# Four planes of expert three loaded ahead of the expert loop, one of them into the sample's rows

## The chip, the core and the metric

The kernel runs on one core of a Trainium2 chip. The metric is device time in microseconds (us) for one launch; several runs were made and their median is given. Engines are named as in the profile: PE is the matmul engine TensorE (PEld its weight loads), DVE is VectorE, ACT is ScalarE, POOL is GpSimd, and SP is the queue that issues most DMA transfers.

## What is computed

One inference step of a one-layer encoder trunk, for 512 prompt tokens and 32 sample tokens of width 1024. The part that matters here is the mixture of experts behind the attention and its residual, and what follows it:

```python
x = x + jnp.dot(merged, w_out)
x = x + moe_ffn(rmsnorm(x, g_ffn), w_group, b_group, w_router, b_router, w_up, w_gate, w_down)
gate = jax.nn.sigmoid(jnp.dot(rmsnorm(x, g_ple), w_ple_gate))
return x + gate * jnp.dot(p_i, w_ple)
# then, over all rows: y = rmsnorm(x, g_final)
# moe_ffn: each token goes to the best of 4 groups and the best 2 of its 8 experts;
# an expert block is  jnp.dot(jax.nn.silu(jnp.dot(xb, w_gate[e])) * jnp.dot(xb, w_up[e]), w_down[e])
```

There are 32 experts. Each has `w_gate` and `w_up` of 1024 x 512 and `w_down` of 512 x 1024, in float32, 2 MB each, so 6 MB an expert.

## The kernel before

The program has no scheduler: each engine's instructions are written in order, and engines wait for each other on semaphores. On chip a partition has room for the rows `x_nat` (5 tiles of 128 rows, the fifth with the 32 sample rows), the work areas `hT` and `xf`, the constant `g_fin` (the final gain, spread over all partitions), and one large `arena`, addressed in KB by `at(kb, ...)`.

Ahead of the expert loop comes the router stage. For each row tile, in the order `ROUTE` = 0, 4, 1, 2, 3, PE multiplies with `w_out` (`out_quarter`), DVE adds the rows into `x_nat`, ACT squares them, scales them to normed rows in `xf` (`scale`, line 1778) and stores those to the DRAM tensor `normed_rows` (line 1780, semaphores `xn_stored` for tiles 0 to 3 and `sample_stored` for tile 4), and PE and DVE work out where each token goes. Then POOL gathers rows from `normed_rows` for each pair of experts (`gather`, line 887, semaphores `xs_in`), PE turns them (`rows_turned`, line 1363), and the loop begins. While PE waits for the first gather it runs a few matmuls that serve nothing but its clock (`keep_busy`, line 1353).

In the loop two experts make a pair. For each expert PE does `gate_up` (line 1373, 32 matmuls of 512 columns that read `w_gate` and `w_up` side by side), turns the hidden rows (line 1387), and does `down` (line 1398, 16 matmuls); ACT and DVE stand between those steps, and POOL scatters the result to the DRAM tensor `expert_rows` (line 891).

The weights of an expert lie in one of three places for `w_gate` and `w_up` (`w_gu`, at 32.5, 0 and 80 KB of the arena, expert e in place e mod 3) and in one of four for `w_down` (`w_dn`; the fourth is the first four tiles of `x_nat`, and only expert 3 uses it). Semaphores `gu_in[k]` and `dn_in[k]` count what has landed. A place of `w_gu` is split in planes: 8 planes c for each of the two matrices, each 128 x 512 elements. SP issues all weight loads in one row of instructions (helper `load`, line 556). Experts 0, 1 and 2 and the `w_down` of expert 3 are loaded ahead of the loop as soon as the areas below them are free: that of expert 0 whole, those of 1 and 2 by planes (`load_planes`), in an order that follows the router stage's use of the arena, and partly behind `sp.wait_ge(xs_in[0], 16)`, that is, after the first gather has landed. From expert 3 on, `next_gate_up(k, e)` waits until PE has done `gate_up` of expert e - 3 (`gu_done`) and loads both matrices whole, and `next_down` waits for `dn_done` in the same way:

```python
        def next_gate_up(k, e):
            sp.wait_ge(gu_done, e - (PLACES - 1))
            load_gu(k, e)
```

With the last experts SP also asks for what the end needs: `p_prompt`, `w_ple`, the first half of `w_ple_gate` and the normed rows of the four prompt tiles, which come back into `x_nat`. After the last `down` and its scatter SP loads each tile's expert results (`arena<-expert_rows`, into `yg`), tile 0 first. DVE adds them with the weights `wts` (`add_experts`, line 2466). Since the normed rows are the rows times their rstd (`nrm[:, 5:9]`), `wts` has been multiplied with it, and the columns `UNIT` of `nrm` hold its inverse, with which ACT and DVE scale back later (`unit`, `third_rstd`, line 2473, `fourth`). The sample's rows were never overwritten in `x_nat`, so for tile 4 none of this is done. At the very end DVE multiplies with `g_fin` (`finish`, line 2516).

## Time and profile before

| | us |
|---|---|
| median of 3 runs | 1022.1 |
| lowest and highest | 1021.7, 1022.69 |
| profiled execution, its own time | 1020.0 |
| its span, first to last instruction | 1017.9 |
| PE busy | 911.9 |
| DVE, ACT, POOL busy | 379.0, 258.3, 141.3 |
| DMA | 265.88 MB, mean 261 GB/s |

The profile is of one execution. Times in it run from the first instruction. The span falls into attention and projections (to about 380 us), the router stage (to about 466 us), the expert loop (to about 931 us) and the end. A time to landing runs from the issue of a transfer by its queue until its semaphore has its last increment. The granted clock is given as a share of 2.4 GHz; 0.50 is 1.2 GHz.

### The profile page before, as it was taken

Reading aid. Unit: us, or ns where it says so; the run is one execution under the profiler, and the core shown is the slowest. Engines: PE = TensorE matmul, PEld = TensorE weight load, DVE = VectorE, ACT = ScalarE, POOL = GpSimd, SP = SyncE. Lnnn points to the kernel's source line nnn. Section 1 sums busy time; section 2 is a strip of 40 time slices with the busy share of each in tenths; the row PEclk is TensorE's granted clock in tenths of the full one; section 3 lists DMA queues with packets and bytes.
Section 4 is the critical chain, followed back from the end, with each engine's and each line's share of the span. In section 5 each row is a group of like instructions: output and inputs, shape, how many; then the busy total and the mean of one; then the engine's idle time right before and its main releaser. Section 6 shows DMA issues by size and latency. Waiting matters only on the chain.

```text
span 1017.9 us, 14245 instructions
## 1 busy us (share of the span) xinstructions
PE 911.9 (90%) x5747; PEld 585.0 (57%) x5750; DVE 379.0 (37%) x973; ACT 258.3 (25%) x525; POOL 141.3 (14%) x146
## 2 busy tenths in 40 slices
PE   7999999989999999989999988788887787888996
PEld 7969995557999997973333322222232222334775
DVE  4279998754233354362111110100110101113696
ACT  6354328664231342231000000000000000002542
POOL 2705432122110000001111101001101011000000
PEclk9999999999999999998999999999999999999998
DMA  8860602005734406487999999999999999997601
GB/s 268 115 162 1 208 1 63 1 2 164 220 77 110 119 2 269 150 311 298 423 423 428 426 429 425 426 427 426 427 425 427 426 427 427 428 422 317 259 22 68
DMA packets 61096, 265.88 MB, mean 261 GB/s; under 512 B 11118, under 2 KB 36094, under 8 KB 47312
## 3 DMA queue, kind: packets, MB, share of 16 engines
q1 hardware_dynamic: 55120, 253.08, 65.1%
q0 software_dynamic: 5296, 9.79, 2.7%
q10 hardware_dynamic: 624, 2.23, 0.6%
q8 instruction: 39, 0.64, 0.3%
q14 instruction: 17, 0.14, 0.0%
HBM read 256.09 MB, written 16.85 MB: 268 GB/s over the span
## 4 chain that ended last, share of the span: by engine, by line
PE 61%; DMA 29%; DVE 4%; issue 3%; ACT 2%; SPq 1%; POOL 0%; DVEq 0%; POOLq 0%; ACTq 0%
DMA arena<-in_w_up 26%; PE ps L1205 14%; PE ps L1373 12%; PE ps L1060 5%; PE ps L1238 4%; PE ps L1526 4%; PE ps L1398 4%; PE ps L1006 3%; PE ps L981 2%; PE ps L1150 2%; PE ps L1129 1%; PE ps L1099 1%; PE ps L943 1%; PE ps L1267 1%; PE ps L936 1%
## 5 line engine op out<-in xcount | busy, mean ns | idle before, releaser
L1373 PE MATMUL ps<-arena,hT 128*64 128x512 f32 x960 | 231.7, 635 | 37.9 <-DMA arena<-in_w_up 37.8
L1373 PEld LDWEIGHTS ps<-arena,hT 128*64 128x64 f32 x960 | 70.1, 139 | 196.6 <-issue 146.9
L2342 DVE TENSOR_TENSOR xf<-xf,ps 128x256 f32<-128x256 f32 x32 | 13.5, 421 | 398.1 <-ACT xf L1819 375.5
L1205 PE MATMUL ps<-arena_merge,arena_merge 128*128 128x256 f32 x624 | 99.7, 287 | 0.0
L891 POOL DMA_INDIRECT expert_rows<-xf,arena x32 | 32.0, 1001 | 422.9 <-ACT xf L1823 396.9
L1398 PE MATMUL ps<-arena,xf 128*64 128x512 f32 x336 | 76.7, 597 | 14.8 <-DVE xf L2345 13.4
L1205 PEld LDWEIGHTS ps<-arena_merge,arena_merge 128*128 128x128 f32 x624 | 87.5, 188 | 0.0
L1205 PE MATMUL ps<-xf_merge,arena_merge 128*128 128x256 f32 x480 | 82.0, 288 | 0.0
L1819 ACT ACTIVATE xf<-ps 128x256 f32<-128x256 f32 x30 | 11.5, 384 | 255.0 <-PE ps L1373 255.0
L1205 PEld LDWEIGHTS ps<-xf_merge,arena_merge 128*128 128x128 f32 x480 | 69.3, 188 | 0.0
L1823 ACT ACTIVATE xf<-ps 128x512 f32<-128x512 f32 x30 | 17.9, 597 | 160.9 <-PE ps L1398 160.9
L1398 PEld LDWEIGHTS ps<-arena,xf 128*64 128x64 f32 x336 | 25.7, 136 | 51.3 <-issue 48.5
L1238 PE MATMUL ps<-arena_merge,arena_merge 128*128 128x256 f32 x304 | 49.0, 286 | 1.2 <-DVE arena_merge L2176 1.0
L1526 PE MATMUL ps<-arena_gate,arena_gate 128*128 128x512 f32 x192 | 44.3, 391 | 1.3 <-DVE arena_gate L2484 0.8
L1238 PEld LDWEIGHTS ps<-arena_merge,arena_merge 128*128 128x128 f32 x304 | 42.9, 191 | 2.5 <-DVE arena_merge L2176 2.0
L2176 DVE TENSOR_TENSOR arena_merge<-arena,arena_merge 128x256 fp32r<-128x256 f32 (+2 forms) x34 | 39.9, 1226 | 9.0 <-ACT arena_merge L1590 9.0
L1060 PE MATMUL ps<-xf_merge,arena_front 128*128 128x272 f32 x256 | 43.2, 289 | 0.0
L1590 ACT ACTIVATE arena_merge<-arena 128x256 fp32r<-128x256 f32 (+3 forms) x43 | 37.1, 919 | 21.3 <-DMA arena<-in_w_branch_a 10.4
L1398 PE MATMUL ps<-hT,xf 128*64 128x512 f32 x160 | 36.5, 598 | 5.2 <-DVE xf L2345 5.2
L1526 PEld LDWEIGHTS ps<-arena_gate,arena_gate 128*128 128x128 f32 x192 | 35.8, 188 | 9.2 <-ACT arena L1861 1.0
L1060 PEld LDWEIGHTS ps<-xf_merge,arena_front 128*128 128x128 f32 x256 | 36.2, 189 | 0.2
L1687 ACT ACTIVATE arena<-arena,stat 128x257 f32<-128x257 f32 (+7 forms) x57 | 29.6, 520 | 4.0 <-DVE stat L2094 4.0
(323 smaller groups left out, 1306.2 us busy)
## 6 DMA issues: line engine op xcount, KB each, us to landing
arena<-in_w_gate SPq DMA_DIRECT2D x30, 2048.0 KB, 30.5
arena<-in_w_up SPq DMA_DIRECT2D x30, 2048.0 KB, 37.3
arena<-in_w_down SPq DMA_DIRECT2D x11, 2048.0 KB, 36.0
arena<-in_w_down SPq DMA_DIRECT2D x20, 1024.0 KB, 30.9
hT<-in_w_down SPq DMA_DIRECT2D x10, 2048.0 KB, 36.5
arena<-in_w_in SPq DMA_DIRECT2D x10, 1024.0 KB, 6.5
arena<-in_w_in SPq DMA_DIRECT2D x3, 2048.0 KB, 11.1
arena<-in_w_gate SPq DMA_DIRECT2D x8, 512.0 KB, 9.0
```

The source lines that it names most:

```text
L891: pool.indirect_dma_start(ys, bass.IndirectOffsetOnAxis(ap=of, axis=0), src, None, bounds_check=row_bound, oob_is_err=False).then_inc(s, 16)
L981: mm = pe.matmul(w[:, a * 512:a * 512 + HALF], rounded(st, "front"), rounded(mv[:, c, a * HALF:(a + 1) * HALF]), start=c == 0 and k == 0, ...
L1006: mm = pe.matmul(ps[0:ROWS[t], 6 + slot, 0:256], rounded(st[:, c, tok(t)]), rounded(mv[:, c, :], "front"), start=c == 0 and k == 0, stop=c ...
L1060: mm = pe.matmul(w[:, a * 512:a * 512 + HALF], rounded(st, "front"), rounded(mv[:, c, a * HALF:(a + 1) * HALF]), start=c == 0 and k == 0, ...
L1205: mm = pe.matmul(w[:, 2 * lo_t:lo_t + hi_t], rounded(st[:, c, cols]), rounded(mv[:, c, lo_t:hi_t]), start=c == 0 and k == 0, stop=c == pla ...
L1238: mm = pe.matmul(w[:, q * QW:(q + 1) * QW], rounded(st[t // 2][:, t % 2, m, :]), rounded(mv[:, m, :]), start=m == 0 and k == 0, stop=m == ...
L1373: mm = pe.matmul(ps[g * BLK:(g + 1) * BLK, 2 + s, :], xsT[:, c, col:col + BLK], expert_columns(k, slice(0, 2), c, g), start=c == 0, stop=c ...
L1398: mm = pe.matmul(ps[g * BLK:(g + 1) * BLK, 6 + s, :], hidT[s][:, c % 2, c // 2 * BLK:(c // 2 + 1) * BLK], dn_at(k, c)[:, g * 512:(g + 1) * ...
L1526: mm = pe.matmul(w[:, cols], rounded(st[:, c, :], "gate"), rounded(mv[:, c, cols], "gate"), start=c == 0 and k == 0, stop=c == KD - 1 and ...
L1590: return act.activation(rounded(dst, stage), src, ACT.Copy)
L1687: act.activation(v, v, ACT.Exp, bias=stat[:, 0, g, j:j + 1], scale=-1.0, accum_out=stat[:, 1, g, j:j + 1]).then_inc(exp_done, 1)
L2176: return dve.tensor_tensor(rounded(v, stage), v, rounded(hi, stage).bitcast(F32), ALU.subtract)
```

## The change

Expert 3 gets four of its eight planes, of both `w_gate` and `w_up`, ahead of the loop, in four "rooms": room 0 is `g_fin`, room 1 is the sample's tile of `x_nat`, room 2 is 4 KB of the arena at 64.5 KB, and room 3 is 2 KB at 68.5 and 2 KB at 112 KB. Rooms 2 and 3 take in what was work space of the router, so five small router tiles move to 78.5 KB (`late`). SP loads rooms 0 and 1 after `load_dn_over_rows(1)`, and rooms 2 and 3 as the last of the early loads. After the first `gate_up` it loads only planes 4 to 7 of expert 3, and `gate_up` of expert 3 reads planes 0 to 3 from the rooms (`rooms`, `every_other`, with the counts of `gu_count`).

Three early loads are also taken out from behind the wait for the first gather: planes 4 to 7 of expert 1's `w_up` and planes 2 and 3 of expert 2's `w_gate` now wait for `xn_stored` only, which the stores of the four prompt tiles' normed rows raise.

Since `g_fin` and the sample's rows are overwritten, `g_final` is loaded at the end instead of at the start, and the sample's normed rows come back from `normed_rows` like those of the prompt. So DVE scales `wts` and makes the inverse for tile 4 too, `third_rstd(0)` gets one more operation, and `fourth(4)` scales while it adds. `keep_busy` reads `ident` in place of `g_fin`.

```diff
--- before.py
+++ after.py
@@ -74,7 +74,7 @@
 BODY = 3
 BODIES = (PAIRS - 1) // BODY
 assert BODIES * BODY == PAIRS - 1 and 2 * BODY % PLACES == 0
-CONSTS = 8
+CONSTS = 7
 SLICES = 4
 
 
@@ -386,7 +386,7 @@
         assert rt_at[lo] <= int(hi * 256)
         return at(first / 256, dims, dt)
 
-    work, keep = (65, 69.25), (130.25, 131.25)
+    work, keep, late = (65, 69.25), (130.25, 131.25), (78.5, 80)
     x_turned = [hb[:, 4 * D:5 * D].rearrange("p (c t) -> p c t", c=KD), xf[:, 4, :].rearrange("p (c t) -> p c t", c=KD),
                 at(78.5, [KD, NS])]
     turned_in = {0: x_turned[0], 1: x_turned[0], 2: x_turned[1], 3: x_turned[0], 4: x_turned[2]}
@@ -400,15 +400,27 @@
     rt_el, rt_t1, rt_t2 = rt(work, [EXPERTS + 8]), rt(work, [EXPERTS + 8]), rt(work, [EXPERTS + 8])
     rt_free, rt_pen = rt(work, [8 + GROUPS]), rt(work, [GROUPS])
     place_hot = rt(work, [2, 2, BLK])
-    rt_thr, rt_step, rt_cnt = rt(work, [PER]), rt(work, [OVER]), rt(work, [EXPERTS])
-    rt_cmp = rt(work, [EXPERTS, PER])
-    rt_over = rt(work, [1])
+    rt_cmp = rt(late, [EXPERTS, PER])
+    rt_thr, rt_step, rt_cnt = rt(late, [PER]), rt(late, [OVER]), rt(late, [EXPERTS])
+    rt_over = rt(late, [1])
     picks = at(69.25, [TILES, EXPERTS], BF16)
     rt_ti = at(69.75, [EXPERTS]).bitcast(I32)
 
     w_gu = [at(32.5, [2, KD, DE]), at(0, [2, KD, DE]), at(80, [2, KD, DE])]
     w_dn = [[at(114.25, [4, D])], [hb[:, 0:4 * D].rearrange("p (c n) -> p c n", c=4)], [at(70.5, [2, D]), at(131.25, [2, D])]]
     w_dn.append([x_nat[:, c:c + 1, :] for c in range(4)])
+
+    def apart(kb, step):
+
+        v = at(kb, [DE])
+        return bass.AP(tensor=v.tensor, offset=v.offset, ap=[v.ap[0], [int(step * 256), 2], [1, DE]])
+
+    ROOMS = [v.rearrange("p (m n) -> p m n", m=2) for v in (g_fin[:, :], x_nat[:, 4, :])] + [at(64.5, [2, DE]), apart(68.5, 112 - 68.5)]
+    ROOM_LOADS = 2 * len(ROOMS)
+
+    def gu_count(e, k, use):
+
+        return use * 32 + (32 * SLICES - 32 if k else 16 * ROOM_LOADS if e >= PLACES else 0)
 
     def dn_place(e):
 
@@ -581,7 +593,6 @@
         load(w_rt[:, :, GROUPS:], A['w_router'][0].rearrange("(p c) n -> p c n", c=KD), consts_in)
         load(b_rt[:, 0:GROUPS], A['b_group'].to_broadcast([P, GROUPS]), consts_in)
         load(b_rt[:, GROUPS:], A['b_router'].to_broadcast([P, EXPERTS]), consts_in)
-        load(g_fin[:, :], A['g_final'].unsqueeze(0).to_broadcast([P, D]), consts_in)
         load(sink_in[:, :], A['attn_sink'].to_broadcast([P, HEADS]), consts_in)
         load_gain(1, consts_in)
         load_gain(2, consts_in)
@@ -658,6 +669,15 @@
 
         load_dn_over_rows(0)
         load_dn_over_rows(1)
+
+        def load_room(c):
+
+            for m in range(2):
+                load(ROOMS[c][:, m], A[('w_gate', 'w_up')[m]][0, PLACES].rearrange("(p c) n -> p c n", c=KD)[:, c], gu_in[0])
+
+        sp.wait_ge(gu_in[0], 32)
+        load_room(0)
+        load_room(1)
         sp.wait_ge(rows_full, 4)
         load_planes(2, 0, 0, 2)
         load_planes(2, 1, 1, 3)
@@ -671,15 +691,20 @@
         load_planes(1, 1, 0, 2)
         load_planes(1, 1, 2, 4)
         sp.wait_ge(rows_full, TILES)
+        sp.wait_ge(xn_stored, 16 * 4)
+        load_planes(1, 1, 4, 6)
+        load_planes(1, 1, 6, 8)
+        load_planes(2, 0, 2, 4)
         sp.wait_ge(xs_in[0], 16)
         load_planes(2, 1, 5, 8)
-        load_planes(1, 1, 4, 6)
-        load_planes(1, 1, 6, 8)
-        for c in range(2, KD, 2):
+        for c in range(4, KD, 2):
             load_planes(2, 0, c, c + 2)
         load_planes(2, 1, 0, 1)
         load_planes(2, 1, 3, 5)
         load_dn_over_rows(3)
+        sp.wait_ge(rt_exp_in, 1)
+        load_room(2)
+        load_room(3)
 
         def next_gate_up(k, e):
 
@@ -692,10 +717,13 @@
             load_dn(k, e)
 
         LOOP = 2 * BODY
-        for e in range(PLACES, PLACES + LOOP):
+        sp.wait_ge(gu_done, 1)
+        for m in range(2):
+            load(w_gu[0][:, m, len(ROOMS):], A[('w_gate', 'w_up')[m]][0, PLACES].rearrange(
+                "(p c) n -> p c n", c=KD)[:, len(ROOMS):], gu_in[0])
+        for e in range(PLACES + 1, PLACES + LOOP):
             next_gate_up(e % PLACES, e)
-            if e > PLACES:
-                next_down(dn_place(e), e)
+            next_down(dn_place(e), e)
         with sp.Fori(0, BODIES - 2) as i:
             for e in range(PLACES + LOOP, PLACES + 2 * LOOP):
                 next_gate_up(e % PLACES, i * LOOP + e)
@@ -723,6 +751,9 @@
         load(w_pg[:, 0:KD // 2], w_pg_d[:, 0:KD // 2], w_pg_in[0])
         sp.wait_ge(xn_stored, 16 * 4)
         load(x_nat[:, 0:4, :], xn_d[0:NP].rearrange("(t p) n -> p t n", p=P), x_in[0])
+        sp.wait_ge(sample_stored, 16)
+        load(x_nat[0:NS, 4, :], xn_d[NP:NT], x_in[0])
+        load(g_fin[:, :], A['g_final'].unsqueeze(0).to_broadcast([P, D]), consts_in)
 
         sp.wait_ge(dn_done, EXPERTS)
         sp.wait_ge(slots_ready, 1)
@@ -1350,7 +1381,7 @@
 
         def keep_busy(n):
             for _ in range(n):
-                pe.matmul(ps[:, 2, :], ident[:, :], g_fin[:, 0:512], start=True, stop=True)
+                pe.matmul(ps[:, 2, :], ident[:, :], ident[:, :].unsqueeze(1).to_broadcast([P, 4, P]), start=True, stop=True)
 
         keep_busy(3)
         pe.wait_ge(index_ready, 3)
@@ -1363,15 +1394,20 @@
                 mm = pe.transpose(w[:, c, :], xs[k][:, c:D:KD], ident[:, :])
             return mm
 
+        def every_other(w, g):
+
+            return w.rearrange("p m (q g j) -> p m q g j", g=2, j=2)[:, :, :, g, :]
+
         def expert_columns(k, m, c, g):
 
-            return w_gu[k][:, m, c, :].rearrange("p m (q g j) -> p m q g j", g=2, j=2)[:, :, :, g, :]
-
-        def gate_up(s, k, col):
+            return every_other(w_gu[k][:, m, c, :], g)
+
+        def gate_up(s, k, col, rooms=[]):
             for c in range(KD):
                 for g in range(2):
                     mm = pe.matmul(ps[g * BLK:(g + 1) * BLK, 2 + s, :], xsT[:, c, col:col + BLK],
-                                   expert_columns(k, slice(0, 2), c, g), start=c == 0, stop=c == KD - 1)
+                                   every_other(rooms[c], g) if c < len(rooms) else expert_columns(k, slice(0, 2), c, g),
+                                   start=c == 0, stop=c == KD - 1)
             return mm
 
         def half_of_expert(k, s, m, bank, col):
@@ -1407,8 +1443,8 @@
                 k, use, d = e % PLACES, i * (2 * BODY // PLACES) + (e // PLACES + 1), dn_place(e)
                 if s == 0:
                     pe.wait_ge(xsT_ready, p + 1)
-                pe.wait_ge(gu_in[k], use * 32 + (32 * SLICES - 32 if k else 0))
-                gate_up(s, k, s * BLK).then_inc(gu_done, 1)
+                pe.wait_ge(gu_in[k], gu_count(e, k, use))
+                gate_up(s, k, s * BLK, ROOMS if body == 0 and e == PLACES else []).then_inc(gu_done, 1)
                 if s == 0:
                     pe.wait_ge(xs_in[(j + 1) % 3], i * 16 + 16 * ((body * BODY + j + 1) // 3 + 1))
                     rows_turned((j + 1) % 3).then_inc(xsT_full, 1)
@@ -1433,7 +1469,7 @@
         pe.wait_ge(xsT_ready, p + 1)
         pe.wait_ge(gate_in[0], 16)
         half_of_expert(k, 0, 0, 1, 0).then_inc(gate_done, 1)
-        pe.wait_ge(gu_in[k], use * 32 + (32 * SLICES - 32 if k else 0) - 16)
+        pe.wait_ge(gu_in[k], gu_count(EXPERTS - 2, k, use) - 16)
         half_of_expert(k, 0, 1, 2, 256).then_inc(gu_done, 1)
         pe.wait_ge(hid_ready, p * 2 + 1)
         turn_hidden(0).then_inc(hidT_full, 1)
@@ -1446,7 +1482,7 @@
         k, use = (EXPERTS - 1) % PLACES, (EXPERTS - 1) // PLACES + 1
         pe.wait_ge(gate_in[1], 16)
         half_of_expert(k, 1, 0, 0, 0).then_inc(gate_done, 1)
-        pe.wait_ge(gu_in[k], use * 32 + (32 * SLICES - 32 if k else 0) - 16)
+        pe.wait_ge(gu_in[k], gu_count(EXPERTS - 1, k, use) - 16)
         half_of_expert(k, 1, 1, 3, 256).then_inc(gu_done, 1)
         pe.wait_ge(rows_in, 32 + 32)
         for c in range(2):
@@ -1868,7 +1904,7 @@
 
         def unit(t):
 
-            return nrm[:, UNIT + t:UNIT + t + 1] if t < TILES - 1 else 1.0
+            return nrm[0:ROWS[t], UNIT + t:UNIT + t + 1]
 
         def third_squares(i):
             t = LAST_ORDER[i]
@@ -2383,7 +2419,9 @@
         link(dve.reciprocal(wts[:, :, 0:1], rt_sum))
         link(dve.tensor_tensor(wts[:, :, 1:2], wts[:, :, 0:1], rt_e21, ALU.mult))
         link(dve.tensor_tensor(wts[:, 0:4, :], wts[:, 0:4, :], nrm[:, 5:9].unsqueeze(2).to_broadcast([P, 4, 2]), ALU.mult))
+        dve.tensor_scalar(wts[0:NS, 4, :], wts[0:NS, 4, :], nrm[0:NS, 9:10], None, ALU.mult)
         dve.reciprocal(nrm[:, UNIT:UNIT + 4], nrm[:, 5:9])
+        dve.reciprocal(nrm[0:NS, UNIT + 4:UNIT + 5], nrm[0:NS, 9:10])
         with dve.Fori(0, BODIES) as i:
             for j in range(BODY):
                 pair(i, j, True)
@@ -2461,7 +2499,7 @@
             r = ROWS[t]
             x = x_nat[0:r, t, :]
             if t == 0:
-                dve.wait_ge(x_in[0], 32)
+                dve.wait_ge(x_in[0], 48)
             dve.wait_ge(gathered[t], 16)
             link(dve.scalar_tensor_tensor(x, yg[t][0:r, 0, :], wts[0:r, t, 0:1], x, ALU.mult, ALU.add))
             dve.scalar_tensor_tensor(x, yg[t][0:r, 1, :], wts[0:r, t, 1:2], x, ALU.mult, ALU.add).then_inc(x3_ready, 1)
@@ -2472,6 +2510,7 @@
             lo, hi = ((0, 1), None, (1, 3), None, (3, 4))[i]
             link(dve.tensor_tensor(v[:, 0:hi - lo], v[:, 0:hi - lo], nrm[:, UNIT + lo:UNIT + hi], ALU.mult))
             if i == 0:
+                link(dve.tensor_tensor(v[0:NS, 1:2], v[0:NS, 1:2], nrm[0:NS, UNIT + 4:UNIT + 5], ALU.mult))
                 for q in range(4):
                     ins = dve.tensor_copy(nrm[32 * q:32 * q + NS, 15:16], v[0:NS, 1:2])
                 ins.then_inc(x3_rstd, 1)
@@ -2506,11 +2545,14 @@
                 for q in range(4):
                     ins = dve.tensor_copy(yo[t][0:NS, q * QW:(q + 1) * QW], sgl[t][32 * q:32 * q + NS, 0:QW])
                 link(ins)
-                dve.tensor_tensor(x_nat[0:NS, t, :], x_nat[0:NS, t, :], yo[t][0:NS, :], ALU.add).then_inc(x4_ready, 1)
+                dve.scalar_tensor_tensor(x_nat[0:NS, t, :], x_nat[0:NS, t, :], nrm[0:NS, UNIT + t:UNIT + t + 1], yo[t][0:NS, :],
+                                         ALU.mult, ALU.add).then_inc(x4_ready, 1)
 
         def finish(i):
             t = LAST_ORDER[i]
             r = ROWS[t]
+            if i == 0:
+                dve.wait_ge(consts_in, 16 * (CONSTS + 1))
             dve.wait_ge(x4_squares, i + 1)
             v = rstd(r, i)
             dve.scalar_tensor_tensor(yo[t][0:r, :], x_nat[0:r, t, :], v, g_fin[0:r, :], ALU.mult, ALU.mult)\
```

On SP, ahead of the loop. The first names are the area written and the tensor read; `128x1024` is two planes, `128x4096` a whole matrix, `128x512` one plane. Before, from the first `w_up` planes of expert 1 to the first load of expert 4:

```order
L556 DMA arena<-in_w_up 128x1024 x2
L556 DMA arena<-in_w_up 128x1536
L556 DMA arena<-in_w_up 128x1024 x2
L556 DMA arena<-in_w_gate 128x1024 x3
L556 DMA arena<-in_w_up 128x512
L556 DMA arena<-in_w_up 128x1024
L556 DMA x_nat<-in_w_down 128x1024
L556 DMA arena<-in_w_gate 128x4096
L556 DMA arena<-in_w_up 128x4096
L556 DMA arena<-in_w_gate 128x4096
```

After, the same place, up to the first of the two shortened loads of expert 3:

```order
L568 DMA arena<-in_w_up 128x1024 x4
L568 DMA arena<-in_w_gate 128x1024
L568 DMA arena<-in_w_up 128x1536
L568 DMA arena<-in_w_gate 128x1024 x2
L568 DMA arena<-in_w_up 128x512
L568 DMA arena<-in_w_up 128x1024
L568 DMA x_nat<-in_w_down 128x1024
L568 DMA arena<-in_w_gate 128x512
L568 DMA arena<-in_w_up 128x512
L568 DMA arena<-in_w_gate 128x512
L568 DMA arena<-in_w_up 128x512
L568 DMA arena<-in_w_gate 128x2048
```

The row of `w_up` loads has grown from two to four and one `w_gate` load stands behind it, all ahead of the 1536 column load (which waits for the first gather); four loads of one plane follow the last `x_nat` load, and expert 3's loads have half the columns.

On SP, behind the last experts, before:

```order
L556 DMA hT<-in_p_prompt 128x4x256
L556 DMA hT<-in_p_sample 32x256
L556 DMA arena<-in_w_down 128x4096
L556 DMA hT<-in_w_ple 128x2x1024
L556 DMA arena<-in_w_ple_gate 128x4096
L556 DMA x_nat<-normed_rows 128x4x1024
L729 TENSOR_LOAD over_i
```

After:

```order
L568 DMA hT<-in_p_prompt 128x4x256
L568 DMA hT<-in_p_sample 32x256
L568 DMA arena<-in_w_down 128x4096
L568 DMA hT<-in_w_ple 128x2x1024
L568 DMA arena<-in_w_ple_gate 128x4096
L568 DMA x_nat<-normed_rows 128x4x1024
L568 DMA x_nat<-normed_rows 32x1024
L568 DMA g_fin<-in_g_final 128x1024
L760 TENSOR_LOAD over_i
```

Two loads have joined behind that of the normed rows: the sample's rows and the final gain.

On DVE, in `third_rstd(0)` and behind it, before (`nrm` holds the row statistics):

```order
L1971 SCALAR_TENSOR_TENSOR nrm<-nrm 128x2
L2473 TENSOR_TENSOR nrm<-nrm 128x1
L2476 COPY nrm<-nrm 32x1 x4
L2466 SCALAR_TENSOR_TENSOR x_nat<-arena,wts,x_nat 128x1024
L2467 SCALAR_TENSOR_TENSOR x_nat<-arena,wts,x_nat 128x1024
```

After:

```order
L2007 SCALAR_TENSOR_TENSOR nrm<-nrm 128x2
L2511 TENSOR_TENSOR nrm<-nrm 128x1
L2513 TENSOR_TENSOR nrm<-nrm 32x1
L2515 COPY nrm<-nrm 32x1 x4
L2504 SCALAR_TENSOR_TENSOR x_nat<-arena,wts,x_nat 128x1024
L2505 SCALAR_TENSOR_TENSOR x_nat<-arena,wts,x_nat 128x1024
```

One operation on the 32 sample rows has come in ahead of the four copies.

## Rows read from the trace of the kernel before

**Rows 1.** The page's 40 slices of 25.4 us: mean DMA share, in tenths.

```profile
DMA  8860602005734406487999999999999999997601
```

**Rows 2.** Stretches: us, busy of each engine, granted clock, DMA share, GB/s.

```profile
457.00:462.00 5.00, 3.92 (x15) 2.19 (x14) 3.04 (x18) 1.60 (x3) 1.46 (x2) 0.50 0.00 2
...
464.80:474.40 9.60, 9.43 (x43) 3.45 (x44) 2.24 (x8) 0.00 (x0) 0.00 (x0) 1.00 0.92 321
474.40:481.20 6.80, 6.28 (x34) 2.84 (x36) 0.84 (x2) 0.98 (x2) 0.00 (x0) 1.00 1.04 427
481.20:487.20 6.00, 5.99 (x28) 1.66 (x24) 0.00 (x0) 0.00 (x0) 1.04 (x1) 1.00 1.02 431
...
605.00:620.00 15.00, 11.81 (x50) 4.56 (x50) 0.85 (x2) 0.98 (x2) 0.99 (x1) 0.89 1.01 424
...
600.00:900.00 300.00, 243.43 (x1052) 84.45 (x1050) 26.26 (x47) 18.65 (x38) 27.19 (x27) 0.97 1.01 426
...
934.00:941.30 7.30, 5.13 (x23) 3.93 (x22) 5.04 (x5) 3.70 (x4) 1.24 (x1) 1.00 0.34 135
```

**Rows 3.** The chain that ended last, in order: start, us, what.

```profile
460.24 4.52 DMA xf<-normed_rows,arena
...
479.99 7.23 PE ps L1373 x32
...
577.90 35.69 DMA arena<-in_w_up
613.63 9.05 PE ps L1373 x32
...
941.31 5.18 DMA arena<-expert_rows
```

**Rows 4.** Timeline of SP's issues: start, us, what, count.

```profile
418.03 11.31 SPq L556 DMA_DIRECT2D x_nat<-in_w_down  x2
431.84 0.33 SPq L556 DMA_DIRECT2D arena<-in_w_gate  x1
...
474.79 0.43 SPq L556 DMA_DIRECT2D arena<-in_w_up  x1
487.24 0.33 SPq L556 DMA_DIRECT2D arena<-in_w_gate  x1
...
492.85 0.33 SPq L556 DMA_DIRECT2D arena<-in_w_down  x1
...
917.74 3.11 SPq L556 DMA_DIRECT2D x_nat<-normed_rows  x1
```

**Rows 5.** Single issues at 382.27, 431.84, 474.79, 487.24: size, us to landing.

```profile
arena<-in_w_gate SPq DMA_DIRECT2D x1, 2048.0 KB, 8.3
...
arena<-in_w_gate SPq DMA_DIRECT2D x1, 512.0 KB, 3.6
...
arena<-in_w_up SPq DMA_DIRECT2D x1, 2048.0 KB, 16.7
...
arena<-in_w_gate SPq DMA_DIRECT2D x1, 2048.0 KB, 9.2
```

**Rows 6.** Last store and its landing, PE's first turn, gathers of 463.14 and 495.04.

```profile
454.28 0.33 ACTq L1780 DMA_DIRECT2D normed_rows<-xf  x1
...
normed_rows<-xf ACTq DMA_DIRECT2D x1, 512.0 KB, 3.6
...
464.89 1.12 PE L1363 MATMUL ps<-ident,xf 128*128 128x128 f32 x8 [0.35 <-DMA xf<-normed_rows,arena]
...
xf<-normed_rows,arena POOLq DMA_INDIRECT x1, 4.4
...
xf<-normed_rows,arena POOLq DMA_INDIRECT x1, 13.5
```

**Rows 7.** Landing of `x_nat`'s load issued at 917.74; VectorE's operation beside the new one.

```profile
x_nat<-normed_rows SPq DMA_DIRECT2D x1, 2048.0 KB, 25.5
...
967.75 0.16 DVE L2473 TENSOR_TENSOR nrm<-nrm 128x1 f32<-128x1 f32 x1
```

## The prediction

> **What bounds the kernel now.** I read the page's 40 slices first. Up to about 380 us TensorE works without a break and the DMA engines are mostly idle; from about 470 us to about 925 us the DMA row stands at nine tenths [rows 1]. That stretch is the expert loop. The table of stretches says the same in numbers: from 600 to 900 us the DMA share is 1.01 at 426 GB/s, while TensorE works 243 of 300 us [rows 2]. The chain of waits changes sides with it: up to 577 us it runs through TensorE's matmuls, from there through the `w_up` loads [rows 3]. So the loop's end is set by how many bytes are moved after its start, at 426 GB/s, plus any time in which the DMA engines stand empty. That is the quantity to follow.
>
> The start of the loop is different. Experts 0, 1 and 2 are loaded ahead, TensorE works at its own pace (7.2 us for a `gate_up`, some 12.5 us between the two issues just named), and SP may ask for expert 3 only after the first `gate_up` (its `w_up` is issued at 474.79) and for expert 4 only after the second (487.24) [rows 3, 4].
>
> **The planes that move.** A plane is 128 x 512 x 4 bytes, 0.262 MB; a load of two planes is 0.524 MB and takes 1.23 us of stream at 426 GB/s. Three things change.
>
> (1) Rooms 0 and 1, 1.05 MB, are issued behind the row load that ends at 429.34. SP's next load comes at 431.84 [rows 4]; four issues at some 0.4 us fit between, and the stream has holes later on, since that next load lands in 3.6 us, what an almost empty queue gives [rows 5]. Cost nothing. Cover: 2.5 us of work in those holes; without it the `w_down` of expert 1 would land up to 2.5 us later, long before its use.
>
> (2) Three loads, 1.57 MB, no longer wait for the first gather of rows but for the stores of the normed rows. The last store is issued at 454.28 and lands 3.6 us later, at 457.9 [rows 6]. The stretch 457 to 462 moves 2 GB/s [rows 2], so they fill a hole.
>
> (3) Rooms 2 and 3, 1.05 MB, come at the end of the early loads, and expert 3 then needs 2.10 MB in place of 4.19 MB.
>
> Together the bytes moved after 464.8 fall by 1.57 - 1.05 + 2.10 = 2.62 MB, which is 6.15 us of stream. That is the full promise.
>
> **Why most of it is lost.** Before, expert 3's `w_up` lands at 474.79 + 16.7 = 491.5 [rows 4, 5]. There is no hole ahead of it: the share is 1.04 and 1.02 in the stretches from 474.4 on [rows 2]. At 487.24, when expert 4 is asked for, 4.3 us of work are still in the queue. I take 6.15 us out of the stream in front of that point. Expert 3's last byte then lands at 485.3, and the queue is empty two microseconds before SP may issue again. Nothing in the change lets TensorE reach the second `gate_up` sooner: it starts on time behind `down` and takes 7.23 us [rows 3]. SP's order puts nothing else in between.
>
> So the gain is not 6.15 us but the difference in expert 4's landing. Before, its `w_gate` landed at 487.24 + 9.2 = 496.4. In an empty queue the same load took 8.3 us (at 382.27) [rows 5], which gives 495.5, a gain of 0.9 us. The other end: a load of 512 KB in an almost empty queue takes 3.6 us, 2.4 more than its bytes; 2.4 + 4.9 us for 2.10 MB gives 494.5, a gain of 1.9 us. I take 0.9, because that row is the same transfer, and keep 1.9 for the range. From there on the DMA stream has no further hole: expert 4's `w_down` is asked for at 492.85, before its `w_gate` has landed.
>
> The Trainium skill, "DMA: Bandwidth & Descriptors", section "Anatomy of one DMA", fits a DMA as 2.0 us plus its bytes at 436 GB/s. For 2.10 MB that is an estimate of 6.8 us; expert 4 would land at 494.0, the gain would be 2.4 us and the whole forecast 1.5 us lower. The row of 8.3 us in this trace speaks against so cheap a restart.
>
> **What it costs at the loop's start.** The three loads of (2) are issued from 457.9 and need 2.4 us and then 3.7 us of stream, so they run to about 464.0. The first gather of rows is issued at 460.24, lands 4.52 us later, and TensorE waits 0.35 us for it [rows 3, 6]. They now share the engines for up to 1.5 us. Upper bound: the gather gets nothing until they are through, 1.5 us. Lower bound: 0, since the third gather met SP's loads from 464.82 on and still landed in 4.4 us. That a gather issued at 495.04 took 13.5 us, under a long queue, shows that such collisions are real [rows 6]. I take 0.6 us. Every issue of SP that is gated by `gu_done` moves with it, so with the queue empty at expert 4 it counts in full.
>
> **What it costs at the end.** `g_final` (0.524 MB) and the sample's rows (0.131 MB) now stand in SP's queue behind the 2 MB of `x_nat`, 1.54 us of stream, ahead of the first load of expert results. `x_nat` landed at 917.74 + 25.5 = 943.2 and the results, issued at 941.31, at 946.5 [rows 3, 4, 7]. From 934 to 941.3 the mean share is only 0.34 [rows 2], so most engines take the new bytes in idle time; only the late ones pass them on. Bounds 0 and 1.5 us; I take 0.5, nearer to zero because 3.3 us lie between the two landings.
> VectorE gets one more linked operation on the sample's rstd, in the chain between the two big gates. Its neighbour takes 0.16 us [rows 7]; with the gap behind it, +0.2 us. The two small operations ahead of the loop lie beside the first `gate_up`, where VectorE works 2.24 of 9.6 us [rows 2], and the sample's scaled addition replaces an addition of the same size; without that cover they would cost 0.4 us. The early load of `g_final` leaves a queue in front of which TensorE waits for no DMA: nothing.
>
> **Sum.** -0.9 + 0.6 + 0.5 + 0.2 = +0.4 us. The profiled execution took 1020.0 us (span 1017.9 us), 2.1 us under the median of 1022.1 us; against its own time the sum gives 1020.4 us, against the median 1022.5 us. With the ends of the bounds: -1.9 + 0.2 = -1.7 and -0.9 + 1.5 + 1.5 + 0.2 = +2.3 us.
>
> **The rivals.**
> A, the forecast: the stream runs dry before expert 4 and gives nearly all back. 1022.5 us, chance 0.60.
> B, a cheap restart: the queue starts again after 2.4 us of fixed cost and neither collision is felt, -1.9 + 0.2: 1020.4 us. For it: it has been empty for only two microseconds, not for thirty as at 382 us. Against: the row of 8.3 us. With a restart of 2.0 us, as the Trainium skill's page has it, it comes out just beyond 0.2% faster. Chance 0.15, half of it on either side of that border.
> C, all moved bytes count: -6.15 + 0.6 + 0.5 + 0.2 = -4.8, 1017.3 us. It needs expert 4's loads to be in the queue before the stream ends, by about 483 us. For it speaks only that the DMA row shows no idle slice there today; against it the 487.24 of SP's issue. Chance 0.10.
> D, slower: the gather comes over a microsecond late just as the clock recovers. The granted clock is 0.50 from 457 to 462 and back at 1.00 in the next stretch but one, after TensorE has worked from 459 us on [rows 2]. In 605 to 620 us, where TensorE idled some 3 us, the mean clock is 0.89 and a `gate_up` takes 9.05 us, 1.8 more than 7.23 [rows 2, 3]. The same in the first `gate_up`, with nearly the full collision: -0.9 + 1.3 + 1.8 + 0.5 + 0.2 = +2.9, 1025.0 us. It decides from an idle time of somewhere above 1 us ahead of the first turn of rows. Against it: 0.35 us is all that is seen now. Chance 0.15.
>
> **Numbers.** About 0.2% (2 us) is what can be told from no change. Faster by more: C and half of B, 0.18. Slower by more: most of D and the upper edge of A, 0.18. Within: 0.64. The range runs from 1019.6 (B with the cheapest restart) to 1025.2 (D); C, and a sum of all bad ends, are left out.
>
> **What would show it.** In the changed profile: three loads issued near 458 us; expert 3's `w_up` load, now 1 MB, landed near 485 to 486 us; a hole of DMA share between that and about 489 us, with SP's issue for expert 4 still near 487 to 488 us; its `w_gate` landed only about 1 us earlier than 496.4; everything in the loop shifted by that and no more. Wrong would be: no hole there (C), a first `gate_up` over 8 us at a lower clock (D), or the results of tile 0 landing much over 5.2 us after their issue (the tail's cost too small).

## The result: slower by 0.38%, outside the range

| | before | after |
|---|---|---|
| median of 17 runs | 1021.85 us | 1025.63 us (1024.03 to 1029.38) |
| ratio | | 1.0038, 95% interval 1.0030 to 1.0047 |
| profiled execution, its span | 1020.0 us, 1017.9 us | 1025.4 us, 1023.4 us |

1022.5 us was forecast, 1019.6 to 1025.2 was the range, and "slower by over 0.2%" had a chance of 0.18. The change costs 3.8 us. I follow the profile after in the order of the prediction.

**The stream at the loop's start.** The stretches of the kernel after, columns as in [rows 2]:

```profile
457.00:462.00 5.00, 4.21 (x13) 2.29 (x14) 2.81 (x17) 1.60 (x3) 1.79 (x2) 0.50 0.69 238
462.00:465.30 3.30, 1.22 (x4) 0.27 (x2) 0.00 (x0) 0.00 (x0) 1.48 (x2) 1.00 0.92 328
465.30:468.60 3.30, 3.30 (x10) 1.96 (x10) 1.98 (x6) 0.00 (x0) 0.00 (x0) 0.52 0.88 263
...
483.00:487.00 4.00, 4.00 (x20) 1.25 (x18) 0.00 (x0) 0.00 (x0) 1.04 (x1) 1.00 0.26 99
487.00:489.10 2.10, 2.05 (x10) 0.42 (x6) 0.00 (x0) 0.00 (x1) 0.00 (x0) 1.00 0.00 0
...
600.00:900.00 300.00, 244.08 (x1050) 84.46 (x1048) 26.24 (x47) 18.62 (x38) 28.25 (x28) 0.96 1.01 426
```

The same in the kernel before, for the second stretch and the last two of the start:

```profile
462.00:465.30 3.30, 2.95 (x7) 0.89 (x7) 0.00 (x0) 0.00 (x0) 1.83 (x2) 0.60 0.71 200
...
483.00:487.00 4.00, 4.00 (x20) 1.08 (x16) 0.00 (x0) 0.00 (x0) 0.00 (x0) 1.00 1.00 423
487.00:489.10 2.10, 0.70 (x4) 0.32 (x2) 0.84 (x3) 0.38 (x1) 0.00 (x0) 1.00 1.10 449
```

The stretch that moved 2 GB/s [rows 2] now moves 238, and the hole that was forecast is there: 99 GB/s from 483 to 487 us, nothing from there to 489.1. The expert loop behind it runs at 426 GB/s as before.

**SP's issues** of the kernel after (columns as in [rows 4]), then three of its landings (columns as in [rows 5]; issued at 476.65, 489.09 and 924.96):

```profile
476.28 0.33 SPq L568 DMA_DIRECT2D arena<-in_w_gate  x1
476.65 0.43 SPq L568 DMA_DIRECT2D arena<-in_w_up  x1
489.09 0.33 SPq L568 DMA_DIRECT2D arena<-in_w_gate  x1
...
920.55 4.04 SPq L568 DMA_DIRECT2D x_nat<-normed_rows  x2
924.96 1.56 SPq L568 DMA_DIRECT2D g_fin<-in_g_final  x1
```

```profile
arena<-in_w_up SPq DMA_DIRECT2D x1, 1024.0 KB, 9.6
...
arena<-in_w_gate SPq DMA_DIRECT2D x1, 2048.0 KB, 8.2
...
g_fin<-in_g_final SPq DMA_DIRECT2D x1, 512.0 KB, 22.3
```

Expert 3's half lands at 476.65 + 9.6 = 486.3. Expert 4 is asked for at 489.09, 1.9 us later than before [rows 4], and its `w_gate` lands at 497.3, not at 495.5.

**TensorE under the gather**, timeline of the kernel after (start, us, line, operation, count, idle time before it and what ended it):

```profile
458.73 4.45 PE L1384 MATMUL ps<-ident 128*128 128x512 f32 x6
465.26 1.88 PE L1394 MATMUL ps<-ident,xf 128*128 128x128 f32 x8 [2.08 <-DMA xf<-normed_rows,arena]
466.93 1.91 PE L1384 MATMUL ps<-ident 128*128 128x512 f32 x2
468.77 7.46 PE L1408 MATMUL ps<-arena,hT 128*64 128x512 f32 x32
```

It idles for 2.08 us in place of 0.35 [rows 6]. The granted clock had recovered earlier (1.00 against 0.60 in the stretch from 462 to 465.3 us above), so the fillers ended sooner, and the gather came later (5.22 us). Then the clock is at 0.52 of full speed (1.2 GHz for nearly the whole stretch) from 465.3 to 468.6: the turn of the rows takes 1.88 us, not 1.12.

**The end**, the chain that ended last in the kernel after (columns as in [rows 3]):

```profile
459.90 5.22 DMA xf<-normed_rows,arena
...
943.56 7.40 DMA arena<-expert_rows
951.05 1.29 DVE x_nat L2504
952.37 1.30 DVE x_nat L2505
953.80 1.94 PE ps L1555 x8
955.75 2.47 PE ps L1544 x32
```

The results of tile 0 take 7.40 us to land, not 5.18 [rows 3]. From their issue to the end of the span it takes 1023.4 - 943.56 = 79.8 us; before it was 1017.9 - 941.31 = 76.6. So 3.2 us of this profile's loss lie in the tail, where I had put 0.7: 2.2 us are the later landing, 0.2 the operation added on VectorE, and 0.8 come with the matmul groups of 1.94 and 2.47 us, which take 1.13 and 1.91 us where the clock holds (run 9).

### The profile page after: what moved, and what is told of

It is laid out like the page before. It is cut to its first block, busy times and chain, and to the rows that moved or that the text cites. A ratio compares the mean times of both kernels' runs of the same rounds, so it can differ in the third digit from the quotient of the medians.

```text
span 1023.4 us, 14261 instructions
## 1 busy us (share of the span) xinstructions
PE 916.1 (90%) x5750; PEld 586.3 (57%) x5750; DVE 379.2 (37%) x976; ACT 258.3 (25%) x525; POOL 141.4 (14%) x146
## 4 chain that ended last, share of the span: by engine, by line
PE 60%; DMA 29%; DVE 5%; issue 3%; ACT 2%; SPq 0%; POOL 0%; DVEq 0%; POOLq 0%; ACTq 0%
DMA arena<-in_w_up 26%; PE ps L1236 13%; PE ps L1408 12%; PE ps L1091 5%; PE ps L1269 4%; PE ps L1562 4%; PE ps L1434 4%; PE ps L1037 3%; PE ps L1012 2%; PE ps L1181 2%; PE ps L1160 1%; PE ps L1130 1%; PE ps L974 1%; PE ps L1298 1%; PE ps L967 1%
## 5 line engine op out<-in xcount | busy, mean ns | idle before, releaser
L1723 ACT ACTIVATE arena<-arena,stat 128x257 f32<-128x257 f32 (+7 forms) x57 | 29.6, 520 | 4.0 <-DVE stat L2130 3.9
```

The costliest lines, as they stand in the source:

```text
L1723: act.activation(v, v, ACT.Exp, bias=stat[:, 0, g, j:j + 1], scale=-1.0, accum_out=stat[:, 1, g, j:j + 1]).then_inc(exp_done, 1)
```

## The experiments

All ratios are to the kernel before, timed beside them. Where the clock falls differs from one execution to the next, so a single profile says what happens and the medians say what it costs.

**1. The operand of the fillers alone.** The kernel before, with the changed line:

```diff
-pe.matmul(ps[:, 2, :], ident[:, :], g_fin[:, 0:512], start=True, stop=True)
+pe.matmul(ps[:, 2, :], ident[:, :], ident[:, :].unsqueeze(1).to_broadcast([P, 4, P]), start=True, stop=True)
```

> The kernel before, with the filler matmuls ahead of the first gather reading ident instead of the final gain, as the change has it. Theory O (the operand matters): the clock rises about 2 us sooner with it, the three filler matmuls end near 463 us instead of 464.5, TensorE idles over 1 us until the gather lands, the clock falls back to 1.2 GHz and the first gate_up starts about 1 us later; time +1 us. Rival (the operand is nothing, only the gather's delay counts in the change): fillers end at 464.5 as before, idle time 0.35 us, time unchanged within 0.1%.

1022.17 us, ratio 1.0000 (0.9991 to 1.0010). The operand costs nothing that these runs can tell.

**2. `g_final` behind the results.** The kernel after:

```diff
 load(x_nat[0:NS, 4, :], xn_d[NP:NT], x_in[0])
-load(g_fin[:, :], A['g_final'].unsqueeze(0).to_broadcast([P, D]), consts_in)
...
+load(g_fin[:, :], A['g_final'].unsqueeze(0).to_broadcast([P, D]), consts_in)
```

The new place is behind all of SP's loads of `expert_rows`.

> The changed kernel, with the load of the final gain issued behind all loads of expert results instead of ahead of them. Theory T (the tail's cost is the gain's 0.5 MB in front of the results): the results of tile 0 land about 5.2 us after their issue again, not 7.4, the clock does not fall ahead of the first big gate, and the time falls by about 3 us from the changed kernel, to about 1 us over the kernel before. Rival S (the sample's rows or the scatter hold the results up): the landing stays above 7 us and the time within 0.5 us of the changed kernel.

1023.16 us, 1.0012 (1.0003 to 1.0021): 2.6 us of the 3.8 gone by moving half a megabyte. The results land in 5.03 us, and from their issue to the end it takes 76.6 us as before.

**3. The three loads back in their place.** The kernel after:

```diff
-sp.wait_ge(xn_stored, 16 * 4)
+sp.wait_ge(xs_in[0], 16)
+load_planes(2, 1, 5, 8)
 load_planes(1, 1, 4, 6)
 load_planes(1, 1, 6, 8)
 load_planes(2, 0, 2, 4)
-sp.wait_ge(xs_in[0], 16)
-load_planes(2, 1, 5, 8)
```

> The changed kernel with the three two-plane loads put back behind the wait for the first gather. Theory T: the gather lands in 4.5 us instead of 5.2; the stream no longer runs dry ahead of expert 4 (2.5 us less work than before against 4.3 us queued), so expert 4's w_gate lands about 2 us sooner than in the kernel before and the loop ends 2 us sooner than before; the tail's 3 us stay: in all +1 to +1.5 us over before, 2.5 us below the changed kernel. Rival R (the rooms' many one-plane loads make the stream slow): the loop ends later than before, time as the changed kernel or above.

1024.69 us, 1.0029 (1.0020 to 1.0039). By the ratios that is 0.9 us better than after; each ratio is known to about 1 us, so this is not clear of noise. 2.5 us had been expected; the stream's 2 us did not come. The gather lands in 4.35 us again.

**4. Those three loads alone**, in the kernel before (the edit of 3 the other way round).

> The kernel before with only the three two-plane loads moved ahead of the first gather's wait; no rooms, nothing changed at the end. Theory T: 1.57 MB or 3.7 us leave the stream where 4.3 us are queued, so it does not run dry and nearly all counts: loop 3.7 us sooner, less 0.7 us for the gather (no fall of the clock, as the fillers end at 464.5): -3 us, 1019 us. Rival D (the collision with the gather costs what it brings, clock and all): 0 to -1 us. Rival R2 (the stream gains nothing from early bytes at all): +0.7 us or more.

1023.07 us, 1.0009 (0.9999 to 1.0018). The 3 us did not come. The stretches of this run:

```profile
488.00:489.00 1.00, 1.00 (x8) 0.22 (x4) 0.00 (x0) 0.00 (x0) 0.00 (x0) 1.00 0.67 268
489.00:490.00 1.00, 0.46 (x4) 0.00 (x0) 0.08 (x1) 0.38 (x1) 0.00 (x0) 1.00 0.22 88
```

Moving 3.7 us of stream ahead empties the queue before expert 4's issue (489.50 here) too. The 4.3 us "in the queue" of my ledger were counted up to a landing, and a landing comes later than the last byte leaves the queue (by 2.4 us for the 512 KB load of [rows 5]); less than that was there to be taken. How much less is seen in the table behind run 15.

**5 and 6. Cut the bytes instead of moving them.** The kernel before, where of one expert's two matrices only one plane each is loaded; in 5 it is expert 3, in 6 expert 8:

```diff
-next_gate_up(e % PLACES, e)
+if e == 3:
+    sp.wait_ge(gu_done, e - (PLACES - 1))
+    for m in range(2):
+        load(w_gu[e % PLACES][:, m, 0:1], A[('w_gate', 'w_up')[m]][0, e].rearrange("(p c) n -> p c n", c=KD)[:, 0:1],
+             gu_in[e % PLACES])
+else:
+    next_gate_up(e % PLACES, e)
```

> The kernel before, with expert 3's load in the loop cut to one plane of each matrix instead of eight, so that the output is not the reference's: 3.67 MB or 8.6 us of stream less, right behind the early loads. Theory L (bytes ahead of expert 4's issue are worth at most what expert 4 lands earlier, since SP may ask for it only after the second gate_up): the stream stands empty for several microseconds ahead of that issue, expert 4's w_gate lands about 1 us earlier than before, the time falls by 1 us at most. Rival B (every byte taken out of the saturated stretch counts at 426 GB/s): -8 to -9 us.

> The kernel before, with the same cut for expert 8 instead of expert 3, so that the output is not the reference's. The same 3.67 MB, but behind five more experts, where a queue of some 30 us stands. Theory L: no hole opens and the time falls by the full 8 to 9 us. If it falls by 1 us or less here too, the stream's bytes do not set the end of the loop and theory L is wrong about the loop as a whole.

3.67 MB are 8.6 us of stream at 426 GB/s. For expert 3: 1022.08 us, 0.9999 (0.9990 to 1.0009), nothing. For expert 8 (four timed runs): 1012.9 us, 0.9914 (0.9899 to 0.9929), 8.8 us, all of it. The stretches of 5:

```profile
476.00:480.00 4.00, 3.48 (x19) 1.59 (x20) 0.77 (x2) 0.00 (x0) 0.00 (x0) 1.00 1.03 413
480.00:484.00 4.00, 4.00 (x20) 1.26 (x18) 0.00 (x0) 0.60 (x1) 1.04 (x1) 1.00 0.45 166
484.00:488.00 4.00, 4.00 (x20) 1.10 (x16) 0.00 (x0) 0.00 (x0) 0.00 (x0) 1.00 0.12 44
```

This is the cleanest picture of the cap. The same bytes are worth nothing ahead of expert 4's issue (488.32 here) and everything behind it, because that issue waits for TensorE and not for the queue.

**7. Rooms alone.** The kernel after with the edits of 2 and 3 together.

> The changed kernel without the three moved loads and with the final gain loaded last: only the four rooms and the sample's way stay. Theory T: no collision with the gather, no held results; left are a gain of up to 1 us in the stream (capped by expert 4's issue) and 0.2 us on VectorE: -0.8 to 0 us against before. Rival R (the rooms themselves cost): +0.7 us or more.

1022.02 us, 1.0006 (0.9997 to 1.0016): four early planes of expert 3 and VectorE's extra operations, nothing else. No gain; the interval reaches from -0.3 to +1.6 us, so the rival (rooms that cost 0.7 us) is not excluded.

**8. Five fillers in run 2**, `keep_busy(5)` for `keep_busy(3)`.

> The changed kernel with the final gain loaded last and five filler matmuls instead of three ahead of the first gather. Theory T: the fillers last until the gather has landed (about 5.2 us after its issue), the clock stays at 2.4 GHz, the first gate_up starts 7.4 us after the gather's issue in every execution instead of 8.9 in some; time 0.5 to 1 us below the same kernel with three, within 0.5 us of before. Rival: the idle time does not matter and the time equals that with three (+1.2 us over before).

1024.62 us, 1.0035 (1.0019 to 1.0050), worse than run 2 instead of better. Three of its nine times lie at 1022.4 to 1022.8, the others at 1024.5 to 1028.4; its profile is one of the three. That five groups at the lower clock overrun the gather in the others is argued, not shown.

**9. The tail alone.** The kernel before, with `g_final`'s load a second time behind the normed rows:

```diff
+load(g_fin[:, :], A['g_final'].unsqueeze(0).to_broadcast([P, D]), consts_in)
...
+if i == 0:
+    dve.wait_ge(consts_in, 16 * (CONSTS + 1))
```

> The kernel before with one more load of g_final's 0.5 MB, at the place where the kernel after has it (behind the sample's rows and ahead of the experts' results), VectorE waiting for it before it finishes tile 0. Everything else is as before, so this prices the tail by itself. Theory (the tail is the largest part of the loss): the results of tile 0 land about 7.4 us behind their issue instead of 5.2, TensorE waits about 2 us there, and the time is 2 to 3 us above the kernel before. Rival (what I predicted for this term): 0.5 us, 1.5 at most; then the rest of the loss has to be looked for in the loop.

1025.07 us, 1.0024 (1.0015 to 1.0033), +2.5 us. Its chain:

```profile
944.93 6.72 DMA arena<-expert_rows
...
954.50 1.13 PE ps L1520 x8
955.63 1.91 PE ps L1509 x32
```

In the three profiles with this load ahead of the results they land in 7.40, 7.55 and 6.72 us; before and in runs 1, 2, 4 and 7 in 5.0 to 6.0 us (means 7.2 and 5.6). That is 1.6 us later. TensorE's clock falls behind it in the kernel after (1.94 and 2.47 us for the two groups that take 1.13 and 1.91 here, 1.4 us more, of which 0.8 reach the end) and neither in this profile nor in that of run 3. How often it does in the timed runs isn't seen.

The order of the landings says where the time goes. In the kernel before, `x_nat` lands 1.9 us after the results are asked for and the results 3.3 us behind it [rows 3, 4, 7]. In run 9 `x_nat` again lands 1.9 us after that (921.31 + 25.5 = 946.8), `g_final` 1.3 us later (924.46 + 23.6 = 948.1), and the results 3.6 us behind `g_final`. In the 2 us ahead of the results' issue the mean DMA share of run 9 is only 0.21.

**10. Idle TensorE without a collision.** The kernel before, `keep_busy(2)` for `keep_busy(3)`.

> The kernel before with two filler groups under the gather instead of three, so that TensorE idles there with no added transfer. Theory (idle TensorE costs through its clock): it idles about 2 us, its granted clock is at 1.2 GHz in part of the first half of gate_up in some executions, and the time is 0 to 1.5 us above the kernel before. Rival (the idle time in the kernel after is harmless, only the later landing of the gather counts): no difference.

1024.01 us, 1.0017 (1.0006 to 1.0027). Its timeline:

```profile
466.19 1.94 PE L1363 MATMUL ps<-ident,xf 128*128 128x128 f32 x8 [2.34 <-DMA xf<-normed_rows,arena]
467.93 1.68 PE L1353 MATMUL ps<-g_fin,ident 128*128 128x512 f32 x2
469.54 7.42 PE L1373 MATMUL ps<-arena,hT 128*64 128x512 f32 x32
```

and two of its stretches, ahead of the idle time and in it:

```profile
463.00:464.00 1.00, 0.84 (x1) 0.00 (x0) 0.00 (x0) 0.00 (x0) 0.85 (x1) 0.50 0.59 127
...
465.00:466.00 1.00, 0.00 (x0) 0.00 (x0) 0.00 (x0) 0.00 (x0) 0.14 (x1) 0.50 0.77 242
```

One filler group less costs 1.7 us here with no byte moved: the turn of the rows at the lower clock, `gate_up` 8.3 us behind the gather's issue instead of 6.7. But it isn't quite the case of the kernel after. There the clock rose, TensorE idled, and the clock fell; here it had not risen from 1.2 GHz when the two groups ended. In run 2 it had risen, TensorE idled as long, and the clock held:

```profile
466.90 1.13 PE L1394 MATMUL ps<-ident,xf 128*128 128x128 f32 x8 [2.37 <-DMA xf<-normed_rows,arena]
```

So the length of the idle time does not decide it alone: of the profiles in which the clock had risen, it fell behind 2.08 us (the kernel after) and 2.38 us (run 12), and held through 2.37 us (run 2) and 1.89 us (run 9). The prediction's "somewhere above 1 us" (rival D) has no row behind it.

**11 and 12. The rooms for expert 4**, without and with the three early loads; both with `g_final` last:

```diff
-load(ROOMS[c][:, m], A[('w_gate', 'w_up')[m]][0, PLACES].rearrange("(p c) n -> p c n", c=KD)[:, c], gu_in[0])
+load(ROOMS[c][:, m], A[('w_gate', 'w_up')[m]][0, PLACES + 1].rearrange("(p c) n -> p c n", c=KD)[:, c], room_in)
...
+if e == PLACES + 1:
+    sp.wait_ge(gu_done, 2)
+    for m in range(2):
+        load(w_gu[1][:, m, len(ROOMS):], A[('w_gate', 'w_up')[m]][0, e].rearrange(
+            "(p c) n -> p c n", c=KD)[:, len(ROOMS):], gu_in[1])
```

> The kernel after with the rooms holding four planes of each matrix of expert four instead of expert three, the three loads back behind the gather's wait, and g_final's load behind the experts' results. Theory (a cap): bytes sent early count only if they come from loads that are issued at or after expert four's issue, since that issue waits for TensorE whatever the queue holds. Here 2.1 MB leave from behind that point and go into the stretch ahead of it, where the kernel before leaves about 2.2 us of the engines' time unused. So about 2.2 us come off, less the 0.2 us of VectorE: near -2 us of the kernel before. Rival (early bytes count for nothing in this loop, or the loop is not bound by its loads): within 0.5 us of it. Rival (all 2.1 MB count): 2.1 MB by 430 GB/s is 4.9 us off.

> The same with the three loads of expert two ahead of the wait for the rows, as in the kernel after. Theory: these 1.5 MB fill the gather's stretch, but what they free lies ahead of expert four's issue as well, so they are worth something only as far as the stretch before that issue is not already empty; it is, so they bring only their collision with the gather: 0.7 us above the run without them, and more where TensorE's granted clock falls. Rival (with expert four's planes early, the lead of these three counts too): another 3 us below it.

1019.14 us, 0.9974 (0.9963 to 0.9985), and 1019.11 us, 0.9972 (0.9959 to 0.9985). The same rooms, the same 2.1 MB, one expert later, and run 7's +0.6 us becomes -2.7: faster than both kernels. This is about all that there was to gain: rooms 2 and 3 are still loaded behind the first gather, so only the 1.05 MB of rooms 0 and 1 leave the busy stretch, 2.5 us of stream. The 4.9 us of the expectation's rival leave that out. One premise of the expectation is wrong: the kernel before has no unused time in that stretch (1.00 and 1.10 above); the bytes count because expert 4 then has less to load behind its issue.

The three early loads neither gain nor cost on top that these runs could tell (each is known to about 1.2 us either way). With them the profile shows 2.38 us of idle time, the lower clock, expert 4 asked for 29.6 us behind the gather's issue instead of 27.2, and still the same time:

```profile
466.73 1.94 PE L1398 MATMUL ps<-ident,xf 128*128 128x128 f32 x8 [2.38 <-DMA xf<-normed_rows,arena]
```

**13 to 15. Four fillers**, `keep_busy(4)`, in run 12, in run 11 and in run 2.

> The kernel with expert four's planes in the rooms, the three early loads and g_final last, with four filler groups under the gather instead of three. Without the fourth, its profile shows TensorE idle for 2.4 us, the granted clock at 1.2 GHz for part of the first gate_up, expert four's issue 2.3 us late, and a hole in the stream behind 490 us; the bytes that the three loads had brought forward went into that hole. Theory (the clock and not the transfer is what the early loads cost here): the fourth group fills the idle time, the issue comes 2 us earlier, the hole goes, and the time is 1 to 2 us below that run, near 1017.5 us. Rival (the collision itself is the price, or the early bytes are lost whatever the clock does): no difference, or worse by what the fourth group overruns the gather (up to 1.5 us).

> The control of the run above: expert four's planes in the rooms and g_final last, the three loads in their old place, and four filler groups. Its idle time was 1.7 us and its clock did not fall. Theory: the fourth group brings nothing here, since the gather lands after 4.4 us, and costs up to 0.5 us where it overruns it; within 0.5 us of the run with three groups. Rival (idle time costs in most executions, unseen in the one profile): 1 us less.

> The kernel after with g_final's load behind the results and four filler groups. With three it stands 1.2 us above the kernel before, of which 0.6 us are there without the early loads too. Theory (idle TensorE and its clock are the rest): 0.5 to 1 us below the run with three. Rival (the gather's later landing is the rest, and five groups were worse because any filler beyond three overruns it): the same or up to 0.7 us worse.

1019.05 us, 0.9976 (0.9964 to 0.9988); 1019.73 us, 0.9979 (0.9969 to 0.9989); 1022.87 us, 1.0011 (1.0001 to 1.0022). None differs from its partner with three, so the 1 to 2 us expected of run 13 and the 0.5 to 1 us of run 15 did not come. The stretches of 13, with the early loads:

```profile
490.00:492.00 2.00, 1.35 (x6) 0.66 (x8) 1.40 (x3) 0.00 (x0) 0.00 (x0) 1.00 0.93 280
...
496.00:500.00 4.00, 4.00 (x20) 1.26 (x18) 0.00 (x0) 0.00 (x0) 1.78 (x2) 1.00 0.97 352
500.00:504.00 4.00, 3.48 (x22) 1.72 (x18) 0.84 (x2) 0.38 (x1) 0.00 (x0) 1.00 0.89 332
```

and of 14, without them:

```profile
496.00:500.00 4.00, 4.00 (x20) 1.27 (x18) 0.00 (x0) 0.00 (x0) 1.41 (x2) 1.00 1.04 436
500.00:504.00 4.00, 3.48 (x20) 1.76 (x18) 0.85 (x2) 0.38 (x1) 0.00 (x0) 1.00 1.00 410
```

In 13 TensorE never idles under the gather and its clock holds, yet most of the lead is gone again. The stream dips below 426 GB/s for two microseconds behind expert 4's issue (489.23) and again around expert 5's (502.06), in all 0.29 + 0.30 + 0.38 = 0.97 of the 1.57 MB. As I read it, the cap is not one point: each issue that waits for TensorE takes what lead is left, until the loads have fallen behind TensorE.

**The unused stream.** The traces say how much of what is taken out comes back as empty time. The table takes the 75 us from 4.5 us behind the issue of the first gather; unused is 75 us times the share by which the mean rate stays under 426 GB/s (1 GB/s is 0.2 us). The bytes taken out are those that no longer have to be moved behind the first gather.

| kernel | taken out, us | mean GB/s | unused, us | more than before, us | time against before, us |
|---|---|---|---|---|---|
| before | | 412 | 2.5 | | |
| run 5, expert 3 cut | 8.6 | 366 | 10.6 | 8.1 | 0.0 |
| run 4, three loads | 3.7 | 392 | 6.0 | 3.5 | +0.9 |
| run 7, rooms for expert 3 | 2.5 | 401 | 4.4 | 1.9 | +0.6 |
| run 2, both | 6.2 | 378 | 8.5 | 6.0 | +1.2 |
| after | 6.2 | 368 | 10.2 | 7.8 | +3.9 |
| run 11, rooms for expert 4 | 2.5 | 410 | 2.8 | 0.4 | -2.7 |
| run 14, the same, four fillers | 2.5 | 412 | 2.5 | 0.0 | -2.1 |
| run 12, with three loads | 6.2 | 386 | 7.0 | 4.6 | -2.9 |
| run 13, the same, four fillers | 6.2 | 395 | 5.5 | 3.0 | -2.5 |

What is taken out ahead of expert 4's issue comes back nearly whole; what is taken out behind it stays out. Each rate is of one execution, so the last two columns agree to about 1 us only. In the profile of the kernel after more comes back than was taken out, as expert 4 is asked for 1.9 us late there; in run 2, whose clock held, it does not.

## Why the prediction was wrong, point by point

| part | forecast, us | measured alone | |
|---|---|---|---|
| stream, with VectorE's operations | -0.9 + 0.2 | +0.6 (-0.3 to 1.6) | run 7 |
| gather collision | +0.6 | +0.9 (-0.1 to 1.8) | run 4 |
| the tail's loads | +0.5 | +2.5 (1.5 to 3.4) | run 9 |
| sum | +0.4 | +4.0 (whole change: +3.9 by its ratio) | |

The parts add up to the whole, but each is known to about 1 us only, so the sum would not show a missing term of that size. Of the 3.6 us between the two sums, 2.0 are the tail's, 1.3 the stream's and 0.3 the gather's.

**The step that failed is the tail's term.** The prediction took 0.5 us, "nearer to zero because 3.3 us lie between the two landings", and 1.5 at most, the stream time of the added bytes. Measured are 2.5 us (1.5 to 3.4), and 2.6 come back when the load moves (run 2). Two things were missed. The mean share of 0.34 [rows 2] was read as room on the engines, and the 3.3 us between the two landings as slack; but the results landed 1.6 us later on average, which by itself is that upper bound, and they land 3.3 to 4.1 us behind the load ahead of them with it (the kernel after, runs 3 and 9) and without it (the kernel before, runs 1 and 4). I read it so that a landing waits for the latest engine, not for the mean; this is argued, as no run separates the engines. And TensorE waits for this landing, with its clock able to fall behind it; I had looked for that (rival D) at the loop's start alone. How much of the 2.5 us is the clock's stays open.

**The stream's step was right in its mechanism and too good in its size.** The queue ran empty where and as forecast, near the landing it named (485.3; measured 486.3), SP's issue did not come earlier (1.9 us later, in fact), and the restart took 8.2 us where 8.3 were taken. The Trainium skill, "DMA: Bandwidth & Descriptors", section "Anatomy of one DMA", fits a DMA of GpSimd's path as 2.0 us plus its bytes at 436 GB/s; carried over to this load of SP's that is an estimate of 6.8 us. The trace gives 8.2, so the fit does not carry over here. But no 0.9 us were gained. Run 7 leaves between -0.3 and +1.6 us where -0.7 was forecast with VectorE's share, and the ledger behind the step was off: of the 4.3 us "in the queue" a part was landing time, and of the 3.7 us that run 4 takes out 3.5 come back unused. In run 7's profile `w_gate` of expert 4 does land 8.1 us after its issue and not 9.2, as forecast; why that microsecond isn't found at the end stays open.

**The gather's step** held in size: 0.6 forecast, 0.9 measured, 5.22 us where 4.52 + 0.6 was expected. Its single profile shows more, by rival D's mechanism: 2.08 us idle, a lower clock, expert 4's issue 1.9 us late. Run 10 shows that a low clock under the gather can cost 1.7 us by itself, though there the clock had never risen. Whether it is what the three loads cost in the kernel after stays open: runs 3 and 4 put the whole effect at 0.9 (neither of them clear of zero), and the fourth filler (run 15) brought nothing.

**The other steps.** Rooms 0 and 1 ahead of the loop, the fillers' operand and the early load of `g_final` cost nothing that runs 1 and 7 can tell. VectorE's added operation in the tail shows as 0.2 us, as forecast: from the landing of the results to the end of the span, runs 2 and 3 take 1020.1 - 943.52 - 5.03 = 71.55 and 1021.8 - 942.63 - 7.55 = 71.62 us, the kernel before and run 9 1017.9 - 941.31 - 5.18 = 71.41 and 1023.1 - 944.93 - 6.72 = 71.45 us. Rivals B and C are refuted by runs 4, 5 and 7. Rival D named the right sign, and its size (1025.0 us) is right by luck: it put 3.1 us at the loop's start, where 0.9 were measured, and 0.5 us in the tail. The lower end of the range, 1019.6, doesn't come out of rival B with the cheapest restart either: 1022.1 - 2.4 + 0.2 is 1019.9.
